# The output projection of a hybrid decoder layer in blocks of 1024 columns over eight banks

### What does this kernel compute?

```python
g = jax.nn.sigmoid(gate_logit).reshape(b, s, N_BRANCHES, D_MODEL)
merged = g[:, :, 0] * o_conv + g[:, :, 1] * o_fox + g[:, :, 2] * o_mem
x = x + merged @ w_out                                   # 2048 x 2048

h2 = _rms(x, norm2_g)
x = x + jnp.square(jax.nn.relu(h2 @ w_up)) @ w_down      # 2048 x 8192, 8192 x 2048
```

### What was edited?

The projection by w_out becomes a quarter -1 of the MLP's machinery: two blocks of 1024 columns (numbers 2 and 3 of that quarter) over all eight banks. Both take their groups as pairs 0, 2, 4, 5, 6, 1, 7, 3 (`OUT_ORDER`), and those at places 5 and 7, the pairs 1 and 3, are groups of seven products. `OUT_K` names them for the s sums; since `lhs_a` holds the merged columns already split, DVE adds the parts again for these sums (`merged_sums`). `turn` counts blocks from the first of w_out.

x is transposed by halves: after the first of the two blocks, in the second one, and after the second, in the MLP's first block. Both run `with_x2(blk, v)`. Its text on DVE and ACT is written out by hand. The banks' copies go to x by `halves_to_x` and the sums by `sums_to_x`; ACT makes the four squares of a half together (`x_squares`), and PE 16 transposes ahead of the second piece of the block's third group (`x2_turns`). The MLP's first block takes its groups in plain order, with those at places 5 and 7 of seven products. The root and its inverse move to that block's end and into the next block. DVE's part for a branch (`branch_taken`) makes both products first and says then that the banks are free; the adds come behind.

```diff
-FIRST_QUARTER = ((ORDER_4_7, (4, 7)), (ORDER_ODD, (3, 5, 7)), (DOWN_3_5_7, (3, 5, 7)), (ORDER_ODD, (1, 3, 5, 7)))
+ORDER_ODD, OUT_ORDER = (0, 1, 2, 3, 4, 5, 6, 7), (0, 2, 4, 5, 6, 1, 7, 3)
+OUT_BLOCKS = (None, None, (OUT_ORDER, (5, 7)), (OUT_ORDER, (5, 7)))
+FIRST_QUARTER = ((ORDER_ODD, (5, 7)), (ORDER_ODD, (3, 5, 7)), (DOWN_3_5_7, (3, 5, 7)), (ORDER_ODD, (1, 3, 5, 7)))
+OUT_K, UP_K, DOWN_K = (1, 3), (1, 3, 5, 7), (1, 3, 5, 7)
...
 def load_order(q):
-    return sorted(range(ff_piece(q), ff_piece(q + 1)), key=lambda n: (freed_by(n), n))
+    pieces = range(max(first(B_WO), ff_piece(q)), ff_piece(q + 1))
+    return sorted(pieces, key=lambda n: (max(freed_by(n), first(B_WO) + 4 if is_fast(n) else 0), n))
...
+            def x_squares(v):            # ScalarE
+                for j in (2 * v, 2 * v + 1):
+                    act.wait_ge(ff_done, 2 * v + j % 2 + 1)
+                    for tok in range(TOK):
+                        if j or tok:
+                            act.wait_ge(squares, 4 + 2 * j + tok)
+                        act.activation(..., ACT.Square, accum_out=...).then_inc(squares, 1)
...
+                def with_x2(blk, v):     # ScalarE
+                    upper(blk, 0)
+                    c_copy(blk, 0)
+                    c_copy(blk, 1)
+                    p1_copy(block_of_sums(blk))
+                    upper(blk, 1)
+                    x_squares(v)
+                    upper(blk, 2)
+                    upper(blk, 3)
+                    x2_hi(4 * v)
+                    x2_hi(4 * v + 1)
+                    t_hi_of(blk, 5)
+                    x2_hi(4 * v + 2)
+                    upper(blk, 4)
+                    x2_hi(4 * v + 3)
+                    fast(blk, 5)
+                    s_hi(S_UP + 2 * v, s_up[2 * v])
+                    upper(blk, 6)
+                    s_hi(S_UP + 2 * v + 1, s_up[2 * v + 1])
+                    fast(blk, 7)
+                    t_hi_of(blk, 7)
...
+                def with_x2(blk, v):     # VectorE
+                    before = FF_BLOCKS * q + blk - 1
+                    lower(blk, 0)
+                    halves_to_x(before, 0)
+                    halves_to_x(before, 1)
+                    sums(*divmod(before, FF_BLOCKS), 0, 1, 2)
+                    lower(blk, 1)
+                    sums_to_x(before, 0)
+                    sums_to_x(before, 1)
+                    lower(blk, 2)
+                    lower(blk, 3)
+                    x2_lo(4 * v)
+                    x2_lo(4 * v + 1)
+                    s_sums(S_UP + 2 * v)
+                    t_of(blk, 5)
+                    x2_lo(4 * v + 2)
+                    lower(blk, 4)
+                    x2_lo(4 * v + 3)
+                    t_lo_of(blk, 5)
+                    fast(blk, 5)
+                    s_lo(S_UP + 2 * v, s_up[2 * v])
...
+                    with_x2(0, 1)
+                    square_root(6, 2)    # ScalarE; VectorE has x2_inverse_root() here
...
+                if q == 0:               # VectorE, second block, between the pieces of its second group
+                    inverse_root(6, 2, r_2, norm2_ready)
...
+            def x2_transposes(v):        # TensorE
+                pe.wait_ge(ff_done, 2 * (v + 1))
+                pe.wait_ge(combined, 3 * (v + 1))
+                pe.wait_ge(tr_taken, G_X2 + 4 * v)
+                for pair in range(4 * v, 4 * v + 4):
+                    transposes(G_X2 + pair, token_tiles(x_sb, PK * pair))
```

More of the change, by code:

```diff
@@ L231, in is_fast @@
 def is_fast(n):
-    if n < first(B_FF):
+    if n < first(B_WO):
         return False
@@ L238, in plain @@
 def plain(n):
-    return n - sum(is_fast(m) for m in range(first(B_FF), n))
+    return n - sum(is_fast(m) for m in range(first(B_WO), n))
 def fast_index(q, blk, at):
-    before = [divmod(b, FF_BLOCKS) for b in range(FF_BLOCKS * q + blk)]
+    before = [divmod(b, FF_BLOCKS) for b in range(-turn(0), FF_BLOCKS * q + blk)]
     return sum(len(fast_at(*b)) for b in before) + fast_at(q, blk).index(at)
@@ L255, in freed_by @@
     if is_fast(n):
-        fasts = [m for m in range(first(B_FF), n - n % 2) if is_fast(m)]
+        fasts = [m for m in range(first(B_WO), n - n % 2) if is_fast(m)]
         return fasts[-3] if len(fasts) > 2 else -1
@@ L1036, in _ @@
+            for n in range(first(B_PROJ), first(B_WO)):
                 split(n)
@@ L1062, in fast @@
                     fast_upper(n, fast_index(q, blk, at))
-                    if q == 0:
-                        for side in range(2):
-                            wo_events(n + side)
                 def t_hi_of(blk, at):
-                    before = [n for n in range(ff_piece(0), ff_piece(q, blk, at)) if is_fast(n)]
+                    before = [n for n in range(first(B_WO), ff_piece(q, blk, at)) if is_fast(n)]
                     t_upper(fast_index(q, blk, at), before[-1] if before else None)
@@ new lines, in sums_to_x, with x2_lo, merged_sums @@
+            def sums_to_x(number, side):
+                dve.wait_ge(combined, 3 * turn(number + 1))
+                dve.wait_ge(x_halved, 2 * turn(number) + side + 1)
+                v = x_half(turn(number), side)
+                dve.tensor_tensor(v, comb[:, 2 * side:2 * side + 2, :], v, ALU.add).then_inc(ff_done, 1)
+            def x2_lo(pair):
+                operand_lo(G_X2 + pair, lhs_b, PK * pair, R_N2)
+            def merged_sums(i):
+                pair = OUT_K[i]
+                dve.wait_ge(tr_taken, G_MERGED + pair + 1)
+                if i:
+                    dve.wait_ge(s_made, 4 * i)
+                hi, lo = [lhs_a[:, part, PK * pair:PK * (pair + 1), :].bitcast(F32) for part in range(2)]
+                dve.tensor_tensor(a_raw.rearrange("p (c t) n -> p c (t n)", t=TOK), hi, lo,
+                                  ALU.add).then_inc(a_copied, 1)
+                s_sums(i)
@@ L1806, in fast @@
                     fast_lower(ff_piece(q, blk, at), fast_index(q, blk, at))
-                    if q == 0:
-                        for side in range(2):
-                            wo_events(ff_piece(q, blk, at) + side)
                 def t_of(blk, at):
@@ L1966, in quarter @@
                 lower(3, 7)
-            for q in range(QUARTERS):
+            for q in range(-1, QUARTERS):
                 quarter(q)
```

356 lines of the change are left out of this document (174 added, 182 removed).

### Where does the old version spend its time?

How to read it: one execution, slowest core, us unless ns; L and a number is a source line. 1 busy time by engine, 2 the same in 40 slices (tenths; PEclk the granted TensorE clock), 3 DMA queues, 4 the chain that set the end, 5 groups by cost and what they waited for, 6 DMA issues and landing times.

```text
span 1602.2 us, 19098 instructions
## 1 busy us (share of the span) xinstructions
PE 1592.8 (99%) x7303; PEld 1323.4 (83%) x7303; DVE 1303.6 (81%) x1451; ACT 919.0 (57%) x1088; POOL 21.4 (1%) x25
## 2 busy tenths in 40 slices
PE   9999999999999999999999999999999999999998
PEld 7888888888888888888888888888888888888887
DVE  5877767655878888876765679999999999999998
ACT  5855455344555555554345557755775577656763
POOL 0000000000000000000000000000000000000000
PEclk9999999999999999999999999999999999999999
DMA  8856554555565666675565755577656765677564
GB/s 320 287 184 186 182 178 153 157 157 170 186 193 175 209 210 204 200 263 187 184 197 184 236 184 185 201 221 227 208 193 215 229 214 187 207 236 236 185 198 142
DMA packets 148234, 323.27 MB, mean 202 GB/s; under 512 B 9008, under 2 KB 9648, under 8 KB 147376
## 3 DMA queue, kind: packets, MB, share of 16 engines
q1 hardware_dynamic: 144336, 314.72, 59.5%
q0 software_dynamic: 3808, 7.34, 3.2%
HBM read 312.59 MB, written 2.10 MB: 196 GB/s over the span
## 4 chain that ended last, share of the span: by engine, by line
PE 95%; DVE 2%; DMA 1%; ACT 1%; issue 1%; SPq 0%; POOL 0%; DVEq 0%; ACTq 0%; POOLq 0%
PE bank L2087 35%; PE bank L2013 33%; PE bank L2320 15%; PE bank L2108 5%; PE bank L1999 2%; PE bank L2034 2%; DMA raw<-in_w_mem_kv 1%; DVE wlo L1232 1%; PE bank L2049 1%; ACT whi L719 0%; DMA x_sb<-junk 0%; PE bank L2219 0%; PE bank L2075 0%; PE bank L2181 0%; PE bank L2240 0%
## 5 line engine op out<-in xcount | busy, mean ns | idle before, releaser
L1232 DVE TENSOR_TENSOR wlo<-raw,whi 128x1024 fp32r<-128x1024 f32 x432 | 520.8, 1224 | 191.2 <-ACT whi L719 187.9
L719 ACT ACTIVATE whi<-raw 128x1024 fp32r<-128x1024 f32 x432 | 454.6, 1057 | 341.3 <-PE bank L2013 225.4
L2013 PE MATMUL bank<-whi,lhs_a 128*128 128x512 f32 x1152 | 357.2, 391 | 0.0
L2087 PE MATMUL bank<-whi,lhs_a 128*128 128x512 f32 x1072 | 330.9, 390 | 0.0
L2013 PEld LDWEIGHTS bank<-whi,lhs_a 128*128 128x128 f32 x1152 | 213.9, 188 | 42.8
L2087 PEld LDWEIGHTS bank<-whi,lhs_a 128*128 128x128 f32 x1072 | 200.6, 188 | 41.3
L2013 PE MATMUL bank<-wlo,lhs_a 128*128 128x512 f32 x576 | 224.5, 390 | 0.0
L2087 PE MATMUL bank<-wlo,lhs_a 128*128 128x512 f32 x536 | 208.8, 390 | 0.0
L2087 PE MATMUL bank<-whi,lhs_b 128*128 128x512 f32 x608 | 188.1, 391 | 0.0
L2087 PEld LDWEIGHTS bank<-whi,lhs_b 128*128 128x128 f32 x608 | 113.5, 188 | 23.1
L2013 PEld LDWEIGHTS bank<-wlo,lhs_a 128*128 128x128 f32 x576 | 108.2, 188 | 22.9
(11 more groups left out here) (320 smaller groups left out, 2233.6 us busy)
## 6 DMA issues: line engine op xcount, KB each, us to landing
raw<-in_w_in SPq DMA_DIRECT2D x208, 512.0 KB, 3.6
raw<-in_w_up SPq DMA_DIRECT2D x76, 512.0 KB, 4.4
raw<-in_w_down SPq DMA_DIRECT2D x74, 512.0 KB, 4.5
raw<-in_w_out SPq DMA_DIRECT2D x32, 512.0 KB, 3.7
raw<-in_w_mem_kv SPq DMA_DIRECT2D x30, 512.0 KB, 6.4
raw_f_a<-in_w_up SPq DMA_DIRECT2D x15, 1024.0 KB, 6.2
raw_f_b<-in_w_down SPq DMA_DIRECT2D x15, 1024.0 KB, 5.0
raw_f_a<-in_w_down SPq DMA_DIRECT2D x12, 1024.0 KB, 5.0
```

Of the source, the lines that this page charges most:

```text
L719: act.activation(whi[n % RING], raw[slot], ACT.Copy).then_inc(hi_ready, 1)
L1232: dve.tensor_tensor(wlo[n % RING], raw[plain(n) % RING], whi[n % RING].bitcast(F32), ALU.subtract).then_inc(lo_ready, 1)
L2013: last = pe.matmul(dst, lhs[:, part, k + kk, s], w[:, kk, :], start=(k + kk == 0 and i == 0), stop=(k + kk == tiles - 1 and i == 2))
L2087: last = pe.matmul(bank[2 * side + tok], lhs[:, part, PK * k + kk, P * tok:P * (tok + 1)], w[:, kk, :], start=(at + kk == 0 and i == 0), s ...
```

### How long did it take before?

| | |
|---|---|
| median of 3 runs | 1604.62 us (1603.7 to 1606.54) |
| profiled execution | 1603.93 us, its span 1602.2 us |
| busy in the span | PE 1592.8 us (99%), DVE 1303.6 (81%), ACT 919.0 (57%), POOL 21.4 (1%) |
| chain that ended last | PE 95%, DVE 2%, DMA, ACT and issue 1% each |
| granted clock of TensorE | full in all 40 slices (mean 1.000) |
| DMA | 323.27 MB, mean 202 GB/s |

### What was expected?

PE was taken as the bound, each new wait paid in full. New waits 1.6 + 3.3 + 1.6 + 1.3 = 7.8 us, less 2.7 saved, gave +5.1: 1609.7 us, range 1603.4 to 1612.4.

### What happened to the run time?

Run time stayed within half a per cent, up by 0.39%.

The changed kernel takes 1609.87 us (median of 6 runs, 1608.94 to 1613.03), the kernel before 1604.16 (6 runs beside it): ratio 1.0039, 95% interval 1.0026 to 1.0052. It is slower, by 5.7 us, where 5.1 was forecast. The profiled execution took 1610.2 us with a span of 1608.5; before it was 1603.93 and 1602.2.

The account below looks back on a forecast made before the run.

Parts of the forecast that it names:

- What PE saves (2.72): Four groups in w_out's two blocks take 21 matmuls in place of 24: 12 x 0.2267 = 2.72 us less.
- (a): Third group, w_out's second and MLP's first block: its split queues on ACT behind four squares; PE stalls 0.8 us in each.
- (b): Fifth group, same two blocks: ACT's t_hi, waiting for DVE's sums, stands ahead of the split; PE stalls 1.65 us in each.
- (c): First group of seven, same two blocks: raw piece's low part late on DVE, 0.5 us, 0.6 more in MLP's; 1.6 both.
- (d): MLP's second block: root and inverse root delay splits and the square that PE transposes; 1.3 us in all.
- (e): Edits priced at nothing: w_out's first block with its sums hidden in DVE's idle time, freeing of branch banks, first loads.
- Rival 3: The 1 MB first loads land 3 us later, w_out's first block pays 2 us more: 1612; chance 0.05.
- Rival 2: No wait of PE at all, so 2.7 us less: 1601.9; chance 0.09.
- rival 1: The cover partly holds: waits of 1 to 5.9 us, change of -2 to +3, about 1605; chance 0.27.
- the prediction's sign: Stretch from w_out's first matmul to the MLP's second block should be longer by 6.5 - 2.7 = 3.8 us.
- Rival 4: PE's clock falls to half at waits of 1.65 us; two such places would give 1615; chance 0.03.

Follow-up runs that it names:

- The run whose waits are 3.98 us: The changed kernel with each square of x made twice by ACT, at the same place; 1619.9 us (one run).
- the 2.14 us at the start of another: The changed kernel with the variance, the root and its inverse moved inside the MLP's first block; 1610.47 us (one run).

### Why was the prediction right, step by step?

**What PE saves (2.72).** Right: 7303 matmuls became 7291, and 6 of them alone measured 1.35.

**(a) The squares, 0.8 twice.** The place was right, the size low: 1.14 and 1.13 by the distance of the matmuls. In the MLP's first block, counted from its first matmul, the squares ended at 929.17 + 0.19 - 919.70 = 9.66 and not 9.35. 0.2 of that are DVE's two sums of a bank (919 to 922 us), 0.78 and 0.80 apart where I had taken 0.69 each; 0.1 are the four squares, 3.05 us for 2.95. From the low part to PE's first matmul it took 0.16 more, which I had taken at nothing here.

**(b) t_hi ahead of a split, 1.65 twice.** Right: 1.58 and 1.60, with ACT idle for t_raw just ahead, as foretold.

**(c) The first group of seven, 0.5 and 1.1.** 0.40 and 0.93, in place. That (b) and (c) are one chain with two ends, so that (b) can't be mended alone, the prediction did not say; the run with only the fifth group's split moved shows it.

**(d) The MLP's second block, 1.3.** 0.80 by distance, and moving the root gave back 1.02. The prediction's own terms give 0.9 for this wait (11.9 for 11.0); the other 0.4 of the 1.3, a split at 8.3 that is wanted at 8.16 and "a little" at the first group of seven, was not there as a wait.

**(e) Nothing in w_out's first block.** Right: PE has no wait in it. Rival 3, late first loads, did not come. Rival 2, no wait at all, and rival 1, 1 to 5.9 us of waits, did not either. From w_out's first matmul (829.47 before, 829.24 after) to the MLP's second block (963.22, 967.63) the way is 4.6 us longer, where the prediction's sign was 3.8.

**The sum.** The seven stalls are 7.58 us by distance, where 7.8 was forecast. That the sum is this close is partly luck: (a) came 0.7 above its term, (b), (c) and (d) 0.1, 0.3 and 0.5 below theirs. What was missing is small change that no term held: each restart costs some 0.1 (the first pair behind a wait takes 0.70 for 0.62), 0.6 to 0.7 in all, and x's transposes in groups of 16 cost 0.18. 7.58 + 0.65 + 0.18 - 2.72 = 5.69, measured 5.68. In the medians the change is 5.7 and 6.4 us; the end of the program adds 0.66 in the one trace and 1.8 in the other, by the late landing of POOL's transfer, which no step of mine had looked at. That the forecast of 5.1 met the median of 5.7 so well rests on such terms too. The upper end of the range, 1612.4, is 0.9 above what the bounds give (1604.62 + 6.9), and no term is named for it. Rival 4, the clock, did not come: in after the granted clock reads 1.00 behind all seven waits, the longest of 1.44 us. The Trainium skill's rule (TensorE: Matmul & The Clock Gate, section HAM oscillation) is that gaps in PE's work bring the lower clock. The run whose waits are 3.98 us agrees with it, and so does the 2.14 us at the start of another; behind 3.09 us the clock stayed full.

### What carries over to other kernels?

When two engines make a third one's operands in program order, look for every new instruction at what split stands behind it, and when PE wants that split: here four squares (3 us of ACT) ahead of one split, and one wait of ACT for DVE ahead of another, turned a saving of 2.7 us into a loss of 5.7. Moving a late split forward helps only if what it passes does not stand ahead of the next one PE wants; repair the chain to its end, and count again, because each stall taken from PE takes slack from its feeders too. A machinery that saves little needs all its operands in time to save anything: with the order mended it kept 2.1 us in its own stretch, and about 1 in the medians, which is within the noise.

### What did the hardware show that I had not expected?

- **The clock falls at waits of TensorE, and not by their length alone.** At two waits of 3.98 us the granted clock was 0.50 for 6.8 and 3.4 us, and the program lost 4.2 us on top of the waits. At 2.14 us in the program's start it was 0.50 for 3.4 us too; at waits of 3.09, 2.53 and 1.80 us it stayed at 1.00.
- **A late landing of POOL's transfer, with a packet of instructions beside it.** Where 16 KB of code were fetched at the end of a 512 KB transfer of POOL, the landing took 5.6 to 7.2 us instead of 5.0, and the end of the program came 0.65 to 2.1 us later. Both traces of the changed kernel have it and none of the three of the kernel before; what makes it late is not shown.
- **A wait costs more than its listed time.** 0.97 listed was 1.13 by distance and 1.25 when it was taken away.
